# Gate columns of w_ada through the MLP weight ring, second x behind four up pieces, DMA transposes one tile later

## The diff under test

The gate columns become four pieces of the MLP ring, used once, between the first UP and the first DOWN, and leave the staging in hidT; the MLP sequence of tile 0 so has 36 pieces, that of the others 32. In `casts`, the four loads of the second x come behind four up pieces (before: two), and the gate's columns behind the 16 up pieces (before: behind four). The held stores wait for w_ada block 8 (before: 9). The DMA transposes begin one tile later: for koutk and u2T at tile 4, for ucT at tile 5.

```diff
-        MLP_SEQ = [("wup", i) for i in range(16)] + [("wdn", i) for i in range(16)]
+        MLP_SEQ = [("wup", i) for i in range(16)] + [("gate", i) for i in range(4)] + [("wdn", i) for i in range(16)]
+        MLP_REST = [("wup", i) for i in range(16)] + [("wdn", i) for i in range(16)]
...
-                 + MIX_SEQ[4:10] + ada(4, 5) + MIX_SEQ[10:] + ada(6, 7, 8, 9) + MLP_SEQ[:2] + xq(1) + MLP_SEQ[2:4]
-                 + ada(10, 11) + MLP_SEQ[4:20] + [("c", "wfb")] + MLP_SEQ[20:])
+                 + MIX_SEQ[4:10] + ada(4, 5) + MIX_SEQ[10:] + ada(6, 7, 8, 9) + MLP_SEQ[:4] + xq(1)
+                 + MLP_SEQ[4:24] + [("c", "wfb")] + MLP_SEQ[24:])
...
-            so = (hb % 3) * 8 if hb < 10 else 16
+            so = (hb % 3) * 8
...
-                         writes=[B_pb[bank]] + ([B_late] if hb == 9 and nn == 3 else []), dur=8 * 0.06)
+                         writes=[B_pb[bank]] + ([B_late] if hb == 8 and nn == 3 else []), dur=8 * 0.06)
...
+                if g == 1:
+                    for part in range(2):
+                        wi = ring_mlp.get("gate", 2 * half + part)
+                        P.pe([mm(V(pb[bank + half], 0, [[1, 512]], n=4), V(cact, (4 * part + k) * 4, [[1, 4]]), W4(wi, k),
+                                 k + part == 0, k + part == 4) for k in range(4)],
+                             reads=wbufs(wi) + C("cact"), writes=[B_pb[bank + half]], dur=4 * MM)
...
+        def piece(kind, pc):
+            if kind == "gate":
+                return wada_d.ap()[10 + pc // 2][:, (pc % 2) * 2048:(pc % 2 + 1) * 2048]
+            return SRC[kind].ap()[pc]
...
-        ring_mlp = Ring([6, 7, 4, 5], MLP_SEQ, MLP_SEQ, first=[8, 9])
+        ring_mlp = Ring([6, 7, 4, 5], MLP_SEQ, MLP_REST, first=[8, 9])
...
-            if t >= (4 if Aname == "A1" else 3):
+            if t >= (5 if Aname == "A1" else 4):
...
-                if t >= 3:
+                if t >= 4:
...
-        mod_gate(1, 0)
         for t in range(NT):
...
             if t == 0:
+                mod_gate(1, 0)
                 cload("pool", "wfb", wfb, wf_d, 524288)
             stage_DOWN(t)
```

More of the change, by code:

```diff
@@ L583, in mod_gate @@
             for half in range(2):
[L584 to L587, removed]
+                if g == 1:
[4 more added lines that the diff above has]
+                             reads=wbufs(wi) + C("cact"), writes=[B_pb[bank + half]], dur=4 * MM)
+                else:
+                    so = stage_ada(4 + half)
+                    P.pe([mm(V(pb[bank + half], 0, [[1, 512]], n=4), V(cact, k * 4, [[1, 4]]), V(hidT, (so + k) * TT, [[1, 512]]),
+                             k == 0, k == 7) for k in range(8)],
+                         reads=B_hid[so:so + 8] + C("cact"), writes=[B_pb[bank + half]], dur=8 * MM)
                 P.dve(tt(V(gbc[g], half * 512, [[1, 512]], n=4), V(pb[bank + half], 0, [[1, 512]], n=4),
@@ L663, in get @@
                 self.n += 1
-                assert (self.seq if n < len(self.seq) else self.rest)[n % len(self.seq)] == (kind, pc), (n, kind, pc)
+                n0 = len(self.seq)
+                t = 0 if n < n0 else 1 + (n - n0) // len(self.rest)
+                assert (self.seq[n] if n < n0 else self.rest[(n - n0) % len(self.rest)]) == (kind, pc), (n, kind, pc)
                 i = self.first[n] if n < len(self.first) else self.slots[n % len(self.slots)]
-                if n < len(self.seq) * (1 + store_tile(kind, pc)):
-                    P.dma("pool", dm(wall(i), SRC[kind].ap()[pc]), writes=wbufs(i), key="cw%d" % i, nbytes=1048576,
-                          dur=0.55, boost=30.0, at=CAST_AT[(kind, pc)] if n < len(self.seq) else None)
+                if t <= store_tile(kind, pc):
+                    P.dma("pool", dm(wall(i), piece(kind, pc)), writes=wbufs(i), key="cw%d" % i, nbytes=1048576,
+                          dur=0.55, boost=30.0, at=CAST_AT[(kind, pc)] if t == 0 else None)
                     if kind == "wout" and pc % 2 == 1:
                         fold_pool(i)
-                    if n >= len(self.seq) * store_tile(kind, pc):
+                    if t == store_tile(kind, pc) and kind != "gate":
                         if (kind == "win" and 4 <= pc < 8) or kind == "wout":
```

## What the kernel has to compute

```python
mod = c_act @ w_ada[l] + b_ada[l]                       # (B, 6D)
sh_a, sc_a, gt_a, sh_m, sc_m, gt_m = (m[:, None, :] for m in jnp.split(mod, N_MOD, axis=-1))
u = _rmsnorm(h, norm_mix_w[l]) * (1.0 + sc_a) + sh_a
q, f_logit, v, g, p = jnp.split(u @ w_in[l], [...], axis=-1)
o_rec = _hgrn2(q, f_logit, v, g, lbs[l], g_norm_w[l])   # gated linear recurrence, chunks of 32
o_pool = _pool_mixer(p, w_pool[l], pool_scale[l])
h = h + gt_a * (concat([o_rec, o_pool]) @ w_out[l])
u = _rmsnorm(h, norm_mlp_w[l]) * (1.0 + sc_m) + sh_m
h = h + gt_m * (square(relu(u @ w_up[l])) @ w_down[l])
return _rmsnorm(h, norm_final_w)
```

## Where the time went without the edit

| | |
|---|---|
| time, median of 3 runs | 2873.79 us (2873.39 to 2877.45) |
| profiled execution, its own time | 2873.12 us |
| its span on the slowest core (core 6) | 2871.6 us |
| spans of the other cores | 2851.0 to 2867.9 us |
| TensorE busy | 2712.2 us, 94% of the span |
| VectorE, ScalarE busy | 1752.6 us (61%), 1360.6 us (47%) |
| GpSimd's DMA queue (software), SyncE's (hardware) | 157.40 MB, 400.48 MB |
| chain that ended last | PE 82%, DMA 14% |

### Profiler output for the unedited kernel

One profiled execution on the slowest core, in us unless ns is written; L12 is line 12 of the kernel. 1 busy time (PEld: TensorE's weight loads), 2 busy tenths in 40 slices (PEclk: granted clock), 3 DMA queues, 4 the chain that ended last, 5 costly groups with the idle time before them and its releaser, 6 DMA issues.

```text
span 2871.6 us, 46980 instructions; the slowest of 8 cores (2851.0 to 2871.6 us)
## 1 busy us (share of the span) xinstructions
PE 2712.2 (94%) x16182; PEld 1374.4 (48%) x16488; DVE 1752.6 (61%) x3405; ACT 1360.6 (47%) x2317; POOL 155.6 (5%) x295
## 2 busy tenths in 40 slices
PE   3769999898899999999999999999999999999998
PEld 2435454353444545454454545445454544545444
DVE  2645566374675757667575766657576565757642
ACT  4555464352644536354452645445264544626321
POOL 2001111100000000000000000000000000000000
PEclk8889999999999999999999999999999999999999
DMA  9989899989748768584766858486685857766454
GB/s 185 174 214 185 151 246 197 228 218 185 223 162 232 191 182 240 163 234 152 237 189 183 241 160 231 148 223 203 185 238 158 228 158 214 212 177 212 130 179 146
DMA packets 277865, 560.91 MB, mean 195 GB/s; under 512 B 150896, under 2 KB 151024, under 8 KB 276096
## 3 DMA queue, kind: packets, MB, share of 16 engines
q1 hardware_dynamic: 235872, 400.48, 47.9%
q0 software_dynamic: 41760, 157.40, 25.2%
HBM read 529.55 MB, written 57.70 MB: 205 GB/s over the span
## 4 chain that ended last, share of the span: by engine, by line
PE 82%; DMA 14%; SPq 1%; issue 1%; DVE 1%; ACT 0%; POOL 0%; another core or an unknown queue 0%; DVEq 0%; POOLq 0%; ACTq 0%
PE pb L502 82%; DMA wsl<-win_s 4%; DMA koutk<-koutT 2%; DMA wsl<-w_in 1%; DMA hidT<-w_ada 1%; DMA wsl<-w_up 1%; DMA wout_s<-wsl 1%; DMA wup_s<-wsl 1%; SPq L727 1%; DMA wdn_s<-wsl 1%; DMA u2T<-xn 1%; DMA rsb<-wpool 1%; DMA wsl<-w_down 1%; DMA ucT<-xn 1%; SPq L525 0%
## 5 line engine op out<-in xcount | busy, mean ns | idle before, releaser
L502 PE MATMUL pb<-wsl,hidT 128*128 128x512 bf16 x3999 | 900.2, 380 | 18.4 <-DMA wsl<-w_down 6.4
L502 PE MATMUL pb<-u2T,wsl 128*128 128x512 bf16 x3914 | 904.6, 379 | 13.4 <-issue 1.8
L502 PEld LDWEIGHTS pb<-wsl,hidT 128*128 128x128 bf16 x4096 | 397.7, 98 | 496.3 <-issue 27.9
L502 PEld LDWEIGHTS pb<-u2T,wsl 128*128 128x128 bf16 x4064 | 386.5, 98 | 442.8 <-issue 7.8
L512 DVE TENSOR_SCALAR pb<-pb 128x512 f32<-128x512 f32 x512 | 356.8, 698 | 266.8 <-PE pb L502 263.4
L508 ACT ACTIVATE hidT<-pb 128x512 bf16<-128x512 f32 x512 | 305.3, 596 | 392.9 <-DVE pb L512 355.3
L502 PE MATMUL pb<-wsl,ucT 128*128 128x256 bf16 (+1 forms) x2988 | 469.3, 310 | 18.4 <-DMA wsl<-win_s 13.5
L502 PE MATMUL pb<-ucT,wsl 128*128 128x512 bf16 x1502 | 344.9, 384 | 33.8 <-DMA wsl<-win_s 23.4
L502 PEld LDWEIGHTS pb<-wsl,ucT 128*128 128x128 bf16 x3008 | 290.7, 98 | 178.5 <-issue 30.8
L516 DVE TENSOR_TENSOR pb<-pb,gbc 128x512 f32<-128x512 f32 x256 | 173.7, 695 | 259.0 <-PE pb L502 258.6
L519 DVE SCALAR_TENSOR_TENSOR S<-S,decs,pb 128x128 f32<-128x128 f32 x1024 | 285.6, 340 | 14.9 <-DVE S L519 6.2
(11 more groups left out here) (109 smaller groups left out, 1846.0 us busy)
## 6 DMA issues: line engine op xcount, KB each, us to landing
wsl<-wup_s SPq DMA_DIRECT2D x216, 512.0 KB, 4.0
wsl<-wdn_s SPq DMA_DIRECT2D x216, 512.0 KB, 3.8
wsl<-win_s SPq DMA_DIRECT2D x150, 512.0 KB, 6.3
xh<-x POOLq DMA_DIRECT2D x64, 512.0 KB, 9.2
wsl<-wout_s SPq DMA_DIRECT2D x60, 512.0 KB, 6.4
out<-xh POOLq DMA_DIRECT2D x60, 512.0 KB, 7.2
wsl<-w_down POOLq DMA_DIRECT2D x40, 512.0 KB, 8.1
wsl<-w_up POOLq DMA_DIRECT2D x38, 512.0 KB, 8.7
```

Of the source, the lines that this page charges most:

```text
L502: return lambda e: e.matmul(out, lhsT=lhsT, rhs=rhs, start=start, stop=stop, **k)
```

## A guess before measuring

TensorE is nearly always busy from about 180 us, so only removed idle time or added matmul work moves the end. 2873.8 - 9 (start) - 5.5 (tile 3) = about 2859 us, range 2848 to 2871.

## On the chip

About level: a run takes 0.43% less time than it did.

The changed kernel takes 2860.94 us (median of five runs, 2854.02 to 2866.22); against the kernel before the ratio is 0.9957 with a 95% interval of 0.9944 to 0.997, that is 12.4 us less (8.6 to 16.1 us of 2873.79). The profiled execution is the fastest of the five, 2854.02 us with a span of 2852.5 us on core 4, so differences between the two profiles (19.1 us) are larger than the timed one. Some executions show a reduced TensorE clock on one die or both and are longer; the ratios leave those out.

A forecast was written before the change was run, and what follows sets the result against it.

The forecast's parts named there:

- Start: Kernel start, through the folded w_out stores and the w_in reload for the second tile: 9 of 14.9 us TensorE wait won.
- The mechanism: At the start: stores wait for one w_ada block less, gate columns stop competing, four up pieces fill TensorE's wait; 9 us.
- the 7 us that were read for one block less: At the start: held stores wait for one block of w_ada less, which was about 7 us earlier.
- the one on the gate pieces: End of the first UP: gate pieces cost TensorE what they did before, other work fills in; no loss counted.
- Tile 3: 680 to 740 us, 14.8 us idle: TensorE transposes replace late DMA ones; 10 us idle removed, 5.5 us net.
- The added work: Tile 3: two sets of 32 transposes at 1.79 us, plus half a set for koutk, add about 4.5 us of TensorE.
- one wait for w_down in tile 3's stretch would stay: Tile 3, 680 to 740 us: one w_down wait should stay; 10 of 14.8 us idle counted as removed.
- The rival: Gate pieces hold ring slots, w_down loads stall TensorE some 8 us each half, start saves nothing; about 2881 us; slower 0.09.

## Review

### Why the prediction was right in the sum and wrong in its parts

The main cause of the measured gain is that tile 3's transposes no longer go through DMA queues that are still full of the last casting loads and weight stores. With the transposes' later tile as the only change the kernel before ran at a ratio of 0.9955 (0.9938 to 0.9971), 12.9 us less; the whole change gave 0.9957, 12.4 us less. When instead the casts and stores of that stretch were taken away and the DMA transposes stayed, the u2T transposes landed in 5.9 us where they had taken 16.7, TensorE's idle time between 620 and 780 us fell from 15.9 to 3.0 us, and the ratio was 0.996, net of a loss in tile 1.

The forecast of 2859 us (measured 2860.94) was a sum of two terms, and both were mis-sized, in opposite directions: by themselves they measured 3.4 us where 9 were forecast, and 12.9 where 5.5 were. That the sum came within 2 us is luck. (The two parts add up to 16.3 us and the whole gave 12.4; their intervals, some 5 to 6 us to each side, allow that.)

- Start, forecast as 9 us won of a 14.9 us wait of TensorE for w_in. The mechanism was right: the first of the held stores of w_in and w_out went out 6.7 us earlier in the mean of the cores (135.7 us against 142.4), close to the 7 us that were read for one block less; four up pieces filled the hole; and idle time between 150 and 200 us fell from 18.9 to 10.7 us (mean of the cores). But with the start's changes alone the ratio was 0.9988 (0.9968 to 1.0009), 3.4 us, and tiles 0 and 1 ended within 1 us of before. The step that failed is the one on the gate pieces: that their loads move to the end of the first UP, where TensorE was busy 176.94 of 178 us and had other work to fill in. They stalled it there: 4.3 us more idle time between 250 and 300 us, and 2.8 us for the clock that fell with it. Without the pieces and their matmuls the kernel took 7.2 us less by the two ratios (0.9932 and 0.9957, whose intervals overlap), of which the matmuls are under 3.8; the idle time there fell back to 0.1 us. The DMA share there had been 0.87 to 0.93 on the cores before and rose to 0.93 to 0.98, and a gate piece is 512 KB for four matmuls, where an up piece feeds sixteen.
- Tile 3, forecast as 10 us of idle time removed, less 4.5 us for TensorE's own transposes, 5.5 us net. Measured: 12.9 us (8.3 to 17.8). The added work was right (80 transposes, at 1.79 us for 32). Two parts were too small. The idle time was read from one core and one stretch of 60 us, and a third of it was held to stay; over the cores it fell by 15.2 us from 560 to 780 us with the later transposes alone (21.6 to 6.4 us). And the clock was left out, though the row read for it showed it: 0.83 in 680 to 740 us, between the two levels of 1.2 and 2.4 GHz, after TensorE had stood 3.83 and 6.17 us. It gave about 5 us more (7.7 to 2.7 us, an estimate from slices of 20 us). 15.2 and 5 less 4.5 is about 16 us, beside a lead of 14.9 us at the end of tile 3 in that profile, which was 10.8 us at tile 14.
- That one wait for w_down in tile 3's stretch would stay: it went too, as TensorE was busy 59.98 of 60 us there. With the transposes off the queues the casting loads of w_down between 640 and 740 us landed in 6.5 to 7.3 us (median, by core), where they had taken 7.7 to 11.0.
- The rival, that gate pieces holding ring slots make the w_down loads late by some 8 us in each half, was the right mechanism at a smaller size: TensorE waited 0.7 us for w_down and 2.8 us for the gate pieces themselves. Its 2881 us don't follow from its terms: two halves of 8 us, nothing won at the start and 5.5 us won at tile 3 give 2884.

The Trainium skill, DMA: Bandwidth & Descriptors, section Queues, rings and completion order, says that each DMA engine takes turns between the queue rows that have work for it, a packet at a time. The trace agrees that both queues are served side by side (64.8% and 28.0% of the engines in the same 100 us); with the casting loads and stores gone the software queue took 7.3% and the transposes 5.9 us instead of 16.7. The turn by packets no run here shows, and the software queue's share alone doesn't settle the time: the koutk transposes of the kernel before, half the size, landed in 6.0 us (median) between 560 and 620 us, where that queue took 34.6%. The page TensorE: Matmul & The Clock Gate, in its part on the clock gate, of the Trainium skill says that the default state is throttled and activity releases it; the trace agrees in that 0.83 was granted with 45.20 of 60 us busy and 1.00 with 59.98.

### What to carry to other kernels

Here a DMA transpose was only as cheap as the DMA queues were free of other work (16.7 us against 5.9): switch from TensorE transposes to DMA ones after the last weight casts and stores, not beside them; 4.5 us of added TensorE work bought a net 12.9 us. When a load moves out of one crowded stretch, price it where it lands, by bytes for each matmul that it feeds. And read an idle stretch with its granted clock, over all cores: a gap can be paid a second time in the clock.

### What was not expected of the hardware

Gaps can cost a part of their length again in clock, and how much varies: before, TensorE stood 15.9 us in 620 to 780 us (mean of the cores) and lost about 4.9 us more at a reduced clock; after, 4.4 us of gaps between 250 and 300 us came with about 2.8 us. But with all MLP weight stores in tile 1, 3.0 us of gaps in 620 to 780 us came with none. With four small gaps between 250 and 300 us (2.20, 0.60, 0.50 and 0.75 us on the profiled core) the granted clock of that stretch was 0.97, and 0.93 on core 1 with two waits of 2.4 and 1.4 us; before it was 1.00 there. These losses are estimates, busy time times what was missing to a granted clock of 1.00.
